# A hybrid decoder layer on eight cores: the LRU heads in pairs with quarter-tile convolutions, the sums' exponentials by DMA, and another layout of the sequences' states

### What does this kernel compute?

```python
def causal_conv(u, w, b, buf):            # 4 taps, each channel by itself
    ext = concatenate([buf, u], axis=1)
    out = b + ext[:, 0:L] * w[0]
    for k in range(1, CONV_W):
        out = out + ext[:, k:k + L] * w[k]

# mixer: proj = h @ w_in, split in gate_lru, x_lru, z, xbc_raw, dt_raw
xl = causal_conv(x_lru, conv_lru_w, conv_lru_b, lru_buf)
# rglru, 16 heads of 128 channels:
r = sigmoid(xl_head @ w_a + b_a);  i = sigmoid(xl_head @ w_x + b_x)
a = exp(-8 * r * softplus(-lambda))
h[t] = a[t] * h[t - 1] + sqrt(1 - a[t]**2) * i[t] * xl[t]     # a scan over the tokens
lru_out = rmsnorm(h * gelu(gate_lru))
# ssd_chunked, 32 heads of 64 channels, 128 states, chunks of 128 tokens:
acum = cumsum(dt * A)                                          # in each chunk
y = (C @ B.T * exp(acum_i - acum_j) * dt_j, lower triangle) @ x + exp(acum) * (C @ h_start)
# running sequences: state = exp(acum_last) * state + B.T @ (x * w_end), y from state likewise
mix = concat(lru_out, ssd_out) @ w_out                         # then a squared-ReLU MLP
```

### What was edited?

Heads go in pairs. The LRU channels of a pair are permuted on the host, so that each 128-partition block holds half of the channels of each head; the convolution is then four matmuls of 64 by 64 (two halves of the rows by two halves of the columns) for each tap and each third, into two banks, and each head's result comes out in its natural order. The stages of a pair lie at fixed distances (`pair_steps`) over 38 jobs, and P and M of a head use the same three f32 buffers, of which there is one set for each head of a pair; before, P and M had a set each. The jobs G of a pair come after P and M of the next. `Eo` is loaded by DMA from exponentials that ScalarE makes once at the start, in place of an activation for each chunk. A sequence's state lies with sixteen consecutive channels on a partition, so its update is one VectorE instruction for 512 columns with one scalar a partition (before: four of 128 columns), and TensorE's product for it is 16 matmuls with 32 columns of weights (before: four with 128).

```diff
-        return z + [(k, 4, h) for h in range(16) for k in "PMG"]
+        heads = []
+        for a in range(8):
+            heads += [(k, 4, 2 * a + j) for j in range(2) for k in "PM"]
+            if a:
+                heads += [("G", 4, 2 * a - 2), ("G", 4, 2 * a - 1)]
+        return z + heads + [("G", 4, 14), ("G", 4, 15)]
...
+PAIR_START = [HEAD0, HEAD0 + 18, HEAD0 + 34, HEAD0 + 50] + [HEAD0 + 66 + 18 * a for a in range(4)]
+PAIR_STEPS = 38
+
+
+def pair_steps(n):
+
+    return [(a, n - t) for a, t in enumerate(PAIR_START) if 0 <= n - t < PAIR_STEPS]
+
+
+CONV_P = {9: 0, 10: 1, 11: 2}
+CONV_M = {12: 0, 13: 1, 14: 2}
+U1_STEP = [34] * 4 + [36] * 4
+GATE_P = {15: (0, 0), 16: (0, 1), 17: (1, 0), 18: (1, 1)}
+GATE_M = {23: (0, 0), 24: (0, 1), 25: (1, 0), 26: (1, 1)}
...
+        dgh = [A.alloc([128, 4, 64], BF16) for _ in range(4)]
...
-        xlp = A.alloc([128, 3 * PW], BF16)
-        rap, iip, mp = (A.alloc([128, 3 * PW], F32) for _ in range(3))
-        xlm = A.alloc([128, NM], BF16)
-        ram, iim, mm = (A.alloc([128, NM], F32) for _ in range(3))
+        xlp, xlm = [A.alloc([128, NU], BF16)], [A.alloc([128, NU], BF16)]
+        rr, ii, mm = zip(*[[A.alloc([128, NM], F32) for _ in range(3)] for _ in range(2)])
...
+        def conv_banks(ti):
+            return [(3, 4), (5, 3), (4, 5)][ti]
+
+        def unit_before(kind, h):
+
+            return ("P", h) if kind == "M" else ("M", h - 2) if h >= 2 else None
...
+        def pe_conv_pair(e, w, kind, a, ti):
+
+            urs, nos = (urP, P_NO) if kind == "P" else (urM, M_NO)
+            c0, n = (PT if kind == "P" else TT)[ti]
+            if kind == "M":
+                c0, n = c0 + 1, min(n, SQ0 - c0)
+            banks = conv_banks(ti)
+            for j in range(2):
+                w.wait_ge(PO, "dg", 2 * a + j)
+                w.wait_ge(AC, "ev", kind, 4, 2 * a + j, 1)
+                if kind == "M" and ti == 2:
+                    w.wait_ge(PO, "ux", kind, 4, 2 * a + j)
+            for i in range(2):
+                ps.wait_free(w, banks[i])
+                ps.hold(banks[i], AC, "cvp", kind, 2 * a + i, ti)
+            for k in range(4):
+                for i in range(2):
+                    for j in range(2):
+                        u = urs[nos[kind, 4, 2 * a + j] % 2]
+                        m = e.matmul(ps_all[64 * j:64 * j + 64, banks[i], 0:n], lhsT=dgh[(2 * a + j) % 4][64 * i:64 * i + 64, k, :],
+                                     rhs=u[64 * i:64 * i + 64, c0 + k:c0 + k + n], start=k == 0, stop=k == 3)
+            if kind == "M" and ti == 2:
+                for k in range(4):
+                    for i in range(2):
+                        for j in range(2):
+                            u = urs[nos[kind, 4, 2 * a + j] % 2]
+                            m = e.matmul(by_seq(ps_all[64 * j:64 * j + 64, banks[i], n:n + 64]), lhsT=dgh[(2 * a + j) % 4][64 * i:64 * i + 64, k, :],
+                                         rhs=samples_of(u)[64 * i:64 * i + 64, :, k:k + 4], start=k == 0, stop=k == 3)
+            m.then_inc(*PE.ev("cvp", kind, a, ti))
...
+                xr16 = xw_s.rearrange("p (m j) -> p m j", j=16)
                 for j in range(4):
-                    ch = 4 * (x - 1) + j
-                    i = e.matmul(ps_all[:, b, 128 * j:128 * j + 128], lhsT=xw_s[:, 128 * ch:128 * ch + 128], rhs=Bm[q % 2][:, 128 * (x - 1):128 * x], start=True, stop=True)
+                    for g in range(4):
+                        i = e.matmul(ps_all[32 * g:32 * g + 32, b, 128 * j:128 * j + 128], lhsT=xr16[:, 32 * g:32 * g + 32, 4 * (x - 1) + j],
+                                     rhs=Bm[q % 2][:, 128 * g:128 * g + 128], start=True, stop=True)
...
+        def act_conv_pair(e, w, kind, a, ti):
+            c0, n = (PT if kind == "P" else TT)[ti]
+            w.wait_ge(PE, "cvp", kind, a, ti)
+            for i in range(2):
+                h = 2 * a + i
+                if a and ti == 0:
+                    w.wait_ge(DV, "q", kind, h - 2)
+                dst = (xlp if kind == "P" else xlm)[i]
+                e.activation(out=dst[:, c0:c0 + n], in_=ps_all[:, conv_banks(ti)[i], 0:n], func=AF.Identity, bias=cols[:, C_CLB + h:C_CLB + h + 1], scale=1.0).then_inc(*AC.ev("cvp", kind, h, ti))
+                AC.at["cv", kind, 4, h] = AC.at["cvp", kind, h, ti]
...
-            if c < 8:
-                w.wait_ge(RB_IN, "rb", g, c)
-                e.activation(out=Eo[s], in_=Rb, func=AF.Exp).then_inc(*AC.ev("eo", g, c))
...
-            n, wd = (NPRE, PW) if kind == "P" else (NU, TW)
-            dst = ((rap, iip) if kind == "P" else (ram, iim))[which]
+            wd = PW if kind == "P" else TW
+            dst = (rr, ii)[which][h % 2]
             bias = (hba, hbx)[which][:, h:h + 1]
             w.wait_ge(PE, "gate", kind, h, which)
-            if h:
-                w.wait_ge(DV, "scan" if which == 0 else "bt", kind, h - 1)
+            before = unit_before(kind, h)
+            if before:
+                w.wait_ge(DV, "scan" if which == 0 else "bt", *before)
...
-            for half in range(2):
-                w.wait_ge(EB_IN[half], "eb", half)
-            for j in range(4):
-                ch = 4 * (x - 1) + j
-                sv = stb[q % 3][:, ch, :]
-                i = e.scalar_tensor_tensor(out=sv, in0=sv, scalar=Eb[:, ch, 4 * q + 3:4 * q + 4], in1=ps_all[:, b, 128 * j:128 * j + 128], op0=MUL, op1=ADD)
-            i.then_inc(*DV.ev("dec", m))
+            w.wait_ge(ES_IN, "es")
+            sv = stb[q % 3][:, 4 * (x - 1):4 * x, :]
+            e.scalar_tensor_tensor(out=sv, in0=sv, scalar=Es[:, 4 * q + 3:4 * q + 4], in1=ps_all[:, b, :].rearrange("p (c n) -> p c n", c=4), op0=MUL, op1=ADD).then_inc(*DV.ev("dec", m))
...
+        def dve_pairs(e, w, n):
+            for a, d in pair_steps(n):
+                h0, h1 = 2 * a, 2 * a + 1
+                if d == 17:
+                    dve_q(e, w, "P", h0)
+                if d == 19:
+                    dve_q(e, w, "P", h1)
+                    dve_aa(e, w, "P", h0)
+                    dve_aa(e, w, "P", h1)
+                if d == 21:
+                    dve_bt(e, w, "P", h0)
+                    dve_scan(e, w, "P", h0)
+                if d == 22:
+                    dve_bt(e, w, "P", h1)
+                    dve_scan(e, w, "P", h1)
+                if d == 25:
+                    dve_q(e, w, "M", h0)
+                if d == 27:
+                    dve_q(e, w, "M", h1)
+                    dve_aa(e, w, "M", h0)
+                    dve_aa(e, w, "M", h1)
+                if d == 29:
+                    dve_bt(e, w, "M", h0)
+                    dve_scan(e, w, "M", h0)
+                if d == 30:
+                    dve_bt(e, w, "M", h1)
+                    dve_scan(e, w, "M", h1)
+                if d == 33:
+                    dve_u(e, w, h0)
+                if d == U1_STEP[a]:
+                    dve_u(e, w, h1)
...
+        def sp_eo(e, w, g, c):
+
+            if c == 8:
+                return
+            prev = two_before(g, c)
+            if prev:
+                w.wait_ge(PE, "y", *prev)
+            c0, s = 128 * c, chunk_no(g, c) % 2
+            e.dma_start(out=Eo[s], in_=ex_dram[8 * g:8 * g + 8, c0:c0 + 128].partition_broadcast(128)).then_inc(*EX_IN[s].ev("ex", g, c))
...
-            e.dma_start(out=stb[q % 3], in_=st_ssd[q].rearrange("(c p) n -> p c n", p=128)).then_inc(*SB_IN[q % 3].ev("stb", q))
+            e.dma_start(out=stb[q % 3], in_=st_ssd[q].rearrange("(p c) n -> p c n", p=128)).then_inc(*SB_IN[q % 3].ev("stb", q))
...
+def _halves(v):
+
+    s = v.shape[:-1]
+    return np.ascontiguousarray(np.swapaxes(v.reshape(s + (8, 2, 2, 64)), -3, -2)).reshape(v.shape)
```

More of the change, by code:

```diff
@@ L74 @@
         CONV_AFTER[ORDER[_i + 1]] = _key
-CONVS = [CONV_AFTER[k] for k in ORDER if k in CONV_AFTER] + [(k, 4, h) for h in range(16) for k in "PM"]
+CONVS = [CONV_AFTER[k] for k in ORDER if k in CONV_AFTER]
 CONV_NO = {k: i for i, k in enumerate(CONVS)}
@@ L95 @@
 STATES_N = LAST_SSQ_N + 2
-LSQ_N = {14 + 2 * h: h for h in range(16)}
+LSQ_N = {24 + h: h for h in range(16)}
 SQ_ALL = [(t, kc) for t in (3, 4, 5) for kc in range(16)]
@@ L212, in build @@
     ea_dram = dscr("ea_dram", [32, 64])
+    ex_dram = dscr("ex_dram", [32, SQ0], BF16)
+    es_dram = dscr("es_dram", [128, 64])
     with ExitStack() as st:
@@ L375, in const_dve @@
             e.memset(ps_all[:, 3:6, :], 0.0)
+            w.wait_ge(PO, "idb", 1)
+            e.tensor_copy(out=ident2[0:64], in_=ident_b[0:64, 0:64])
+            e.tensor_copy(out=ident2[64:128], in_=ident_b[64:128, 64:128])
             w.wait_ge(C_IN, "cols")
@@ L397, in build @@
         urM = A.alloc2([128, 1140], BF16)
+        DG = A.off
         dg = A.alloc2([128, 4, 128], BF16)
+        MISC2 = A.off
+        A.off = DG
+        dgh = [A.alloc([128, 4, 64], BF16) for _ in range(4)]
+        A.off = MISC2
         scT = A.alloc([128, 24, 48], BF16)
@@ L589, in pe_conv @@
             i.then_inc(*PE.ev("cv", *key))
```

(102 more changed lines are left out.)

77 lines of the change are left out of this document (38 added, 39 removed).

### What did one profiled run look like?

The page is one execution under the profiler, slowest core; times in us unless marked ns, Lnnn a source line. Parts: engine busy times, 40 slices in busy tenths (PEclk is TensorE's granted clock), DMA queues, the critical chain, the costliest instruction groups (busy, mean ns, idle before and its releaser), DMA issues.

```text
span 2567.9 us, 40417 instructions; the slowest of 8 cores (2551.2 to 2567.9 us)
## 1 busy us (share of the span) xinstructions
PE 2371.9 (92%) x16136; PEld 1500.0 (58%) x16176; DVE 1111.4 (43%) x1835; ACT 902.8 (35%) x1285; POOL 366.5 (14%) x638
## 2 busy tenths in 40 slices
PE   6989898899996888999889999999999999999994
PEld 3556565565664555565556566666666666666662
DVE  3512654636646656666651165223213312331255
ACT  4423553545647665555553322100110011001132
POOL 1021231122311112222210000000000000000000
PEclk9999999999998899999999999999999999999997
DMA  8213344333333257888436565444444444444433
GB/s 228 80 28 63 73 78 72 57 67 74 73 76 68 53 108 161 179 184 185 125 94 168 107 144 94 68 73 74 68 73 73 68 74 73 69 74 72 69 58 139
DMA packets 160872, 241.44 MB, mean 94 GB/s; under 512 B 33808, under 2 KB 108304, under 8 KB 160688
## 3 DMA queue, kind: packets, MB, share of 16 engines
q0 software_dynamic: 38448, 131.71, 31.6%
q1 hardware_dynamic: 121088, 102.69, 14.6%
q10 hardware_dynamic: 1152, 4.46, 0.4%
HBM read 333.47 MB, written 37.05 MB: 144 GB/s over the span
## 4 chain that ended last, share of the span: by engine, by line
PE 77%; DVE 7%; DMA 6%; ACT 5%; issue 3%; SPq 1%; DVEq 0%; ACTq 0%
PE ps L564 25%; PE ps L1739 18%; PE ps L1721 18%; PE ps L1708 5%; PE ps L584 4%; DMA arena<-ac_dram 4%; PE ps L541 2%; DVE arena L1352 1%; PE ps L598 1%; DMA arena<-xp 1%; DVE arena L1330 1%; ACT arena L1001 1%; DVE arena L1185 1%; DVE arena L1848 1%; ACT arena L1011 1%
## 5 line engine op out<-in xcount | busy, mean ns | idle before, releaser
L564 PE MATMUL ps<-arena 128*128 128x364 bf16 (+4 forms) x6048 | 988.3, 320 | 17.1 <-DVE arena L1097 6.6
L564 PEld LDWEIGHTS ps<-arena 128*128 128x128 bf16 (+1 forms) x6048 | 585.7, 99 | 352.5 <-issue 34.9
L1721 PE MATMUL ps<-arena 128*128 128x364 bf16 (+1 forms) x3072 | 475.6, 317 | 0.0
L1739 PE MATMUL ps<-arena 128*128 128x364 bf16 (+1 forms) x3072 | 475.1, 317 | 0.0
L1721 PEld LDWEIGHTS ps<-arena 128*128 128x128 bf16 x3072 | 299.9, 98 | 175.1 <-issue 0.6
L1739 PEld LDWEIGHTS ps<-arena 128*128 128x128 bf16 x3072 | 300.0, 98 | 174.5
L1770 ACT ACTIVATE arena<-ps 128x728 f32<-128x728 f32 (+1 forms) x128 | 72.8, 621 | 753.0 <-PE ps L1721 753.0
L1821 DVE TENSOR_TENSOR arena<-arena 128x1088 bf16<-128x1088 f32 x64 | 82.7, 1292 | 379.0 <-ACT arena L1770 379.0
L1443 POOL TENSOR_SCALAR arena<-arena 128x128 bf16<-128x128 bf16 x304 | 204.3, 686 | 84.5 <-PE ps L584 82.3
L1837 DVE TENSOR_TENSOR arena<-ps,arena 128x728 f32<-128x728 f32 (+1 forms) x128 | 86.7, 719 | 269.6 <-PE ps L1739 269.6
L584 PE MATMUL ps<-arena 128*128 128x364 bf16 (+3 forms) x912 | 146.2, 309 | 2.1 <-ACT arena L831 2.1
(11 more groups left out here) (204 smaller groups left out, 2062.1 us busy)
## 6 DMA issues: line engine op xcount, KB each, us to landing
arena<-w_in POOLq DMA_DIRECT2D x72, 512.0 KB, 6.5
arena<-w_up POOLq DMA_DIRECT2D x64, 512.0 KB, 5.3
arena<-w_down POOLq DMA_DIRECT2D x64, 512.0 KB, 5.2
arena<-ac_dram SPq DMA_DIRECT2D x32, 512.0 KB, 6.1
s_ssd<-arena SPq DMA_DIRECT2D x16, 1024.0 KB, 9.5
arena<-w_out POOLq DMA_DIRECT2D x32, 512.0 KB, 6.3
arena<-xm SPq DMA_DIRECT2D x12, 728.0 KB, 9.8
arena<-xr SPq DMA_DIRECT2D x16, 544.0 KB, 4.1
```

The source lines that it names most:

```text
L564: i = e.matmul(out, lhsT=wt[:, kc, :], rhs=xn[:, kc, c0:c0 + n], start=kc == 0, stop=kc == 15)
L1721: m = e.matmul(bks[:, ti, 0:nt], lhsT=sl[:, kc, :], rhs=hpT[:, kc, t0:t0 + nt], start=kc == 0, stop=kc == 15)
L1739: m = e.matmul(bks[:, ti, 0:nt], lhsT=sl[:, jc, :], rhs=hbuf[:, jc, t0:t0 + nt], start=jc == 0, stop=jc == 15)
```

### How fast was the old version?

| | |
|---|---|
| time, median of 3 runs | 2576.61 us (2556.14 to 2582.64) |
| span of the profiled execution, slowest core | 2567.9 us |
| spans of the eight cores | 2551.2 to 2567.9 us |
| PE busy (matmuls) | 2371.9 us, 92% |
| DVE busy | 1111.4 us, 43% |
| ACT busy | 902.8 us, 35% |
| POOL busy | 366.5 us, 14% |
| chain that ended last, by engine | PE 77%, DVE 7%, DMA 6%, ACT 5%, issue 3% |
| mean granted TensorE clock | 0.970 |

### Did it help?

Faster: a run takes 1.4% less time than it did.

The changed kernel is faster by 1.4%: the ratio of its times to those of the kernel before is 0.9864, with a 95% interval from 0.9822 to 0.9906. That is 35 us, with the interval 24 to 46 us, from 2576.6 us to about 2541.6 us. Two of its five executions took 2534.39 and 2538.09 us, and the median of all five, 2653.4 us, is not used, as in the other three the four cores of one die ran at a lower granted clock than the others (0.83 to 0.92 against 0.98).

A forecast was written before the change was run, and what follows sets the result against it. TensorE, busy for 92% of the span, was taken to bound the kernel. Waits -40, clock -10, convolutions -20, states +20 and shared buffers +5 gave -45 us, from 2576.6 to 2532 us, 8 times in 10 between 2480 and 2590.

The forecast's parts named there:

- Its sum, -45 us: Whole kernel: -40 waits, -10 clock, -20 convolutions, +20 states' products, +5 shared buffers, taking 2576.6 us to 2532 us.
- terms for waits: Heads' round: 40 of TensorE's 65 us of waits for ScalarE's tanh out of the gates' banks would go.
- the states' products: 64 state updates: 16 small matmuls each, 0.5 to 0.95 us instead of 0.32 us, adding 20 us in all.
- the shared buffers: P and M sharing buffers in the heads' round: VectorE's scans can stop the gates, costing 5 us.
- the gaps beside the chunks: Heads' round beside the chunks: TensorE busy only 37 of 50 us at clock 0.86, against 47.7 beside the sequences' states.
- The clock: Heads' round: the granted clock is low only where the gaps are, so 10 us go with the waits.
- The convolutions: Convolutions of the heads: half the time if quarters run together; 20 us off, with weight loads not fully hidden.
- The theory that all four quarters run at once: Convolutions: the four quarters start together as column halves do today, 0.06 us each, so convolutions take half.
- The exponentials by DMA: New loads of exponentials lie in stages whose DMA share is about 0.3, and cost nothing.
- ScalarE's relief: ScalarE loses the exponentials of the sums; counted among the reasons for 40 us less of TensorE's waits, without its own size.
- The opposite case: Quarters and 32-column tiles run serially: convolutions +61 us, states' products +40, against 50 gained; 2628 us. Slower by over 1%: 0.15.

### Why was the prediction right, and which of its steps missed?

The forecast was 2532 us, with 2480 to 2590 us as the range and 0.70 for faster by over 1%. The measured 2541.6 us lies inside, and the direction was right. Its sum, -45 us, is close to the 43 us by which the two rounds of heads and output projection shortened (749.4 to 706.5 us from the first job to the last), but its terms for waits and for the states' products were far too large, the one for the shared buffers had the wrong sign, and those errors balance. That the number came so close is luck.

**The main cause is the order in pairs.** With nothing but the pairs left of the change, those two rounds took 726.3 us in place of 749.4 us: 23 us of the 43. Before, ScalarE's tanh of the next head waited 30.4 us for VectorE's scan of the same buffer, and TensorE waited 65.1 us behind the tanh. With distances of several jobs between the stages and a set of buffers for each head of a pair, that wait for VectorE is 0.6 us; with the pairs alone it fell from 31.5 to 3.4 us by the mean of the cores. Whether the distances or the buffers do it was not separated. The prediction had this last step the other way round: it took 5 us as the cost of a head's P (the tokens ahead) and M (its own tokens) sharing buffers. There is no such cost in the trace.

**Waits: 40 us were expected to go, 20.6 us went** (79.7 to 59.1 us of idle TensorE in the two rounds). This is the step that failed. Ahead of the gates 47 us did go, 65.6 to 18.4 us by the mean of the cores; but 28.5 us came back ahead of the convolutions. In the longest of these waits, 8.45 us, ScalarE comes to the bank late, behind the chunk's exponential, a table load and the roots of two heads in one piece. With ScalarE's emptyings of the convolutions' and gates' banks put first in each step of the list of jobs the rounds took 18.5 us less, but the waits ahead of the convolutions fell only to 23.9 us and this longest one stayed (8.54 us), so what would remove them is open. The prediction also had the place wrong: it saw the gaps beside the chunks, but in the 50 jobs there the idle time fell by 4 us only (45.9 to 42.2 us), and in the 94 jobs beside the sequences' states by 13 us (30.2 to 16.9 us). "TensorEngine Tiling (Array Packing)" of the Trainium skill, under PSUM Bottleneck, warns that after a four times faster TensorE the copy out of PSUM may become the bottleneck; here that is a small part, as the waits ahead of the convolutions were 25.2 us with whole matmuls and 28.5 us with quarters.

**The clock: 10 us were expected, 17.7 us came** (37.6 to 19.9 us). The low clock lay where the gaps were, as forecast, and it left the stages in which the gaps closed: in the 94 jobs from the first state on, where idle time fell by 13 us, its cost fell from 10.9 to 1.5 us, while in the 25 jobs ahead of them, where idle time rose from 22.8 to 27.6 us, it stayed (12.8 and 13.3 us). Part of this is counted in the waits as well.

**The convolutions: 20 us were expected, an estimated 24 us less stand on TensorE's list, and 15 us reached the end of the two rounds.** A third of a pair's convolution took 0.71 us against 1.18 to 1.27 us with whole matmuls, and with whole matmuls put back the two rounds took 721.2 us. The theory that all four quarters run at once is right. The rest was taken up by waits that the longer convolutions fill (55.5 us of idle time with whole matmuls, 59.1 us with quarters) and by the clock (15.6 and 19.9 us). The whole times, 1.1% and 1.4% below the kernel before, don't separate these two kernels.

**The states: +20 us were expected, and it is nothing.** The 16 products take 0.40 us and not 0.5 to 0.95 us, so they cost 5 us; TensorE's waits for VectorE's updates are shorter by as much. With the layout of before put back, the rounds took 706.8 us against 706.5 us.

**The exponentials by DMA were said to cost nothing.** That held: with ScalarE making them again the rounds took 706.4 us. But the prediction also counted ScalarE's relief among the reasons for shorter waits, and that was wrong: in the stretch from 220 to 730 us 28 us of its work went, and its waits for VectorE and the sums' broadcasts were 122 us in place of the 96 us with the exponentials made by ScalarE (means of the cores). That the loads delay the broadcasts is not shown: they landed in 6.8 to 7.6 us with the loads and in 6.3 and 6.5 us without.

The opposite case, quarters and 32-column tiles one after the other and 2628 us, did not come; the quarters start in fours within 10 ns, which rules it out.

### What carries over to other kernels?

A wait of TensorE for ScalarE should be followed one engine further back: here a good part of it ended at VectorE's scan of a buffer, and room between the stages with a pair's own buffers brought 23 us of 43 without taking any work away. When work is put in pairs, look at where what empties TensorE's banks stands among the doubled pieces of work; putting it first in each step was worth another 18.5 us in the two rounds. The longest wait stayed, so an experiment should be checked at the very wait that it was made for. And taking work from an engine that waits behind a load, by adding a load, gave nothing back here.

### What did the runs show of the hardware?

Quarter tiles of 64 by 64 with fresh weights in each matmul start in fours within 10 ns, and the fours follow 146 to 171 ns apart at 346 columns, where whole matmuls start 146 to 150 ns apart; the same work takes 1.18 to 1.27 us with whole ones in place of 0.71 us, 1.7 to 1.8 times as long. Tiles of 64 by 32 with 128 columns also start in fours, 62 to 110 ns from four to four (16 in 0.40 us), with weights read at a stride of 16 elements; no run has them without the stride. "TensorE: Matmul & The Clock Gate" of the Trainium skill, under "Wait — 56ns, not 53.3ns?", gives about 25 ns as the least time from start to start; between matmuls in different tiles the trace has less, 3 to 4 ns within a four, and 25 ns only as the mean of the 16. Cores of one execution came to the same job up to 50 us apart (673 to 723 us at the start of round 4, with the emptyings first), while their 1119 us of the MLP agreed within about 3 us. The four late cores had lost 47 to 52 us to the clock's lower level by then, the others 10 to 21 us.
